# Reordering one slot of a bidirectional recurrence pipeline: gate projection before head outputs, first states before second states

### Which function is being tuned?

```python
def layer(x, cond, s0_h, s0_r, pos, p):
    ...
    h = rmsnorm(x, p["norm_mix"]) * (1.0 + sc_m) + sh_m
    y, S_a, S_b = token_mixers(h, p, s0_h, s0_r, pos)
    x = x + g_m * y
    h = rmsnorm(x, p["norm_ffn"]) * (1.0 + sc_f) + sh_f
    gate, up = jnp.split(h @ p["w_up"], 2, axis=-1)
    x = x + g_f * ((jax.nn.silu(gate) * up) @ p["w_down"])
    return x, S_a, S_b

def token_mixers(h, p, s0_h, s0_r, pos):
    qa, zf, zb, ia, ga, qb, kb, vb, gb = jnp.split(h @ p["w_in"], IN_OFFSETS, axis=-1)
    lg_f, k_f = hgrn_gate(zf, p["lb"][0])   # log f and k = (1 - lb) sigmoid(-z)
    lg_b, k_b = hgrn_gate(zb, p["lb"][1])
    o_a, S_a = bidirectional_scan(heads(silu(qa)), k_f, k_b, heads(ia), lg_f, lg_b, s0_h)
    o_a = head_norm(o_a, p["hgrn_norm"], center=False) * silu(ga)
    ...                                     # qh, kh: retention heads, with 2-D rope on latent tokens
    o_b, S_b = bidirectional_scan(qh, kh, kh, heads(vb), gam_f, gam_b, s0_r)
    o_b = head_norm(o_b, p["ret_norm"], center=True) * silu(gb)
    return concatenate([o_a, o_b], -1) @ p["w_out"], S_a, S_b

# in each chunk:  A = (q k^T with decay, masked);  o = A v + (q exp(bcum)) S
#                 S = exp(b_last) S + (k exp(b_last - bcum))^T v
```

### Which lines change?

Order of TensorE's work in one slot, before and after (items in brackets):

- before: two projections [t]; transposes [t-6]; q projection [t]; outputs [t-7]; rope products [t]; sums [t-6]; output gate projection `g` [t-7]; scores [t-6]; transposes [t-2]; values [t-1]; `ss` [t-7]; sums [t-2]; ada.
- after: two projections [t]; transposes [t-6]; transposes [t-2]; q projection [t]; `g` projection [t-7]; outputs [t-7]; rope products [t]; sums [t-2]; sums [t-6]; scores [t-6]; values [t-1]; `ss` [t-7]; ada.

VectorE, before: gates of both directions [t-1]; decay sums; `end` [t-8]; q or rope products [t]; chain [t-6]; `sgg` product [t-7]; masks [t-6]; Qm [t-1]; centred values [t-1]; chain [t-2]. After: gate of direction 0; `end`; gate of direction 1; decay sums; q or rope products; `sgg` product; chain [t-2]; chain [t-6]; Qm; masks; centred values. ScalarE takes the keys of [t-2] right after those of [t-6], and the square of the outputs (`sqh`) after the `sgg` sigmoid and the logarithms of [t]. The rope temporaries become two sets that alternate by block; the second lies in buffers of the HGRN2 gates.

```diff
@@ slot_groups: the order of the PSUM banks @@
     if w.second is not None:
         g.append((("t3", l, w.second), "A"))
-    if w.proj is not None:
-        if kind == 0:
-            g.append((("q", l, w.proj), "AD"))
-        elif rope:
-            g += [(("rk", l, w.proj), "D"), (("rq", l, w.proj), "D")]
+    if w.first is not None:
+        g.append((("t2", l, w.first), "A"))
+    if w.proj is not None and kind == 0:
+        g.append((("q", l, w.proj), "AD"))
     if w.out is not None:
         g.append((("g", l, w.out), "AD"))
+    if w.proj is not None and kind == 1 and rope:
+        g += [(("rk", l, w.proj), "D"), (("rq", l, w.proj), "D")]
     if w.second is not None and item(w.second)[0] == 1:
         g.append((("a", l, w.second), "D"))
-    if w.first is not None:
-        g.append((("t2", l, w.first), "A"))
@@ build_program @@
-        tq, tk = RH[:, 20480:20992], RH[:, 20992:21504]
-        aq, ak, bq, bk = SG[1], QSB[1], LN[0], LN[1]
+        ret_tmp = [(RH[:, 20480:20992], RH[:, 20992:21504], SG[1], QSB[1], LN[0], LN[1]),
+                   (RH[:, 28672:29184], RH[:, 29184:29696], BB[0], BB[1], EP[0], EP[1])]
@@ tensor_program, slot @@
                     transposes(l, w.second, 3)
-                if w.proj is not None:
-                    if kind == 0:
-                        project(hw[:, 0, :, :], hb, ("q", l, j))
-                if w.out is not None:
-                    outputs(l, w.out)
...
-                if w.second is not None:
-                    state_sums(l, w.second, 3)
+                if w.first is not None:
+                    transposes(l, w.first, 2)
+                if w.proj is not None and kind == 0:
+                    project(hw[:, 0, :, :], hb, ("q", l, j))
                 if w.out is not None:
...
                     project(gw[k4], hT[:, :, b4 * TB:(b4 + 1) * TB], ("g", l, w.out))
+                    outputs(l, w.out)
+                if w.proj is not None and kind == 1 and b > 0:
+                    tq, tk = ret_tmp[i % 2][:2]
...
+                if w.first is not None:
+                    state_sums(l, w.first, 2)
+                if w.second is not None:
+                    state_sums(l, w.second, 3)
                 if w.second is not None:
                     scores(l, w.second)
-                if w.first is not None:
-                    transposes(l, w.first, 2)
...
-                if w.first is not None:
-                    state_sums(l, w.first, 2)
@@ scalar_program, slot @@
-                        if t % 5 == 0:
+                        tq, tk = ret_tmp[i % 2][:2]
+                        if i == 0:
                             aw.wait_ge(s["k"], C("k", (l, j - 1, 1)))
-                        elif ORDER1[l][i - 1] > 0:
-                            aw.wait_ge(s["pj_full"], C("pj_full", ("rq", l, j - 1)))
+                        elif i == 1:
+                            aw.wait_ge(s["Qm"], C("Qm", (l, j - 2, 1)))
+                            aw.wait_ge(s["Km"], C("Km", (l, j - 2, 1)))
                         else:
-                            aw.wait_ge(s["qr"], C("qr", (l, j - 1)))
+                            aw.wait_ge(s["qr"], C("qr", (l, j - 2)))
...
                     keys_out(l, w.second, 3)
+                if w.first is not None:
+                    keys_out(l, w.first, 2)
...
-                    aw.wait_ge(s["o"], C("o", (l, w.out)))
-                    if p4 is not None:
-                        aw.wait_ge(s["pj_full"], C("pj_full", ("ss",) + p4))
-                    ac.activation(out=sqh[:, :], in_=pO[:, :], func=AF.Square).then_inc(s["sqh"], 1)
...
                         ac.activation(out=LN[d], in_=SG[d], func=AF.Ln, scale=sm(O_OML + o_),
                                       bias=sm(O_LB + o_)).then_inc(s["ln"], 1)
+                if w.out is not None:
+                    aw.wait_ge(s["o"], C("o", (l, w.out)))
+                    if p4 is not None:
+                        aw.wait_ge(s["pj_full"], C("pj_full", ("ss",) + p4))
+                    ac.activation(out=sqh[:, :], in_=pO[:, :], func=AF.Square).then_inc(s["sqh"], 1)
...
-                if w.first is not None:
-                    keys_out(l, w.first, 2)
@@ vector_program, slot (gates takes one direction d; end is the former block of w.end) @@
-                if w.gate is not None and item(w.gate)[0] == 0:
-                    gates(l, w.gate)
+                if hgrn_gate:
+                    gates(l, w.gate, 0)
+                if w.end is not None:
+                    end(l, w.end)
+                if hgrn_gate:
+                    gates(l, w.gate, 1)
...
-                        if n > 0:
-                            vw.wait_ge(s["qr"], n)
+                        if n > 1:
+                            vw.wait_ge(s["qr"], n - 1)
+                        if i == 1:
+                            vw.wait_ge(s["Km"], C("Km", (l, j - 2, 1)))
...
-                if w.second is not None:
-                    chain(l, w.second, 3)
                 if w.out is not None:
...
                     ve.tensor_tensor(out=sgg[:, :], in0=pg[:, :], in1=sgg[:, :], op=ALU.mult).then_inc(s["pj_dve"], 1)
+                if w.proj is not None and rope_now:
+                    for g, dst in (("rk", bk), ("rq", bq)):
...
+                if w.first is not None:
+                    chain(l, w.first, 2)
                 if w.second is not None:
-                    masks(l, w.second)
+                    chain(l, w.second, 3)
...
+                if w.second is not None:
+                    masks(l, w.second)
                 if w.gate is not None and item(w.gate)[0] == 1 and item(w.gate)[1] % 2 == 0:
                     centred_values(l, w.gate)
-                if w.first is not None:
-                    chain(l, w.first, 2)
```

More of the change, by code:

```diff
@@ L276, in count_events @@
                         C.add("gx%d" % stage, (l, j))
-                for stage, j in ((3, w.second), (2, w.first)):
+                for stage, j in ((2, w.first), (3, w.second)):
                     if j is None:
@@ L799, in slot @@
                     project(gw[k4], hT[:, :, b4 * TB:(b4 + 1) * TB], ("g", l, w.out))
+                    outputs(l, w.out)
+                if w.proj is not None and kind == 1 and b > 0:
+                    tq, tk = ret_tmp[i % 2][:2]
+                    for g, src in (("k", tk), ("q", tq)):
+                        pw.wait_ge(s["pj_act"], C("pj_act", (g, l, j)))
+                        po = wait_bank(("r" + g, l, j))
+                        pe.matmul(po[:, :], lhsT=rmat[:, :], rhs=src, start=True, stop=True).then_inc(s["pj_full"], 1)
+                if w.first is not None:
+                    state_sums(l, w.first, 2)
+                if w.second is not None:
+                    state_sums(l, w.second, 3)
                 if w.second is not None:
                     scores(l, w.second)
-                if w.first is not None:
-                    transposes(l, w.first, 2)
                 if w.gate is not None and item(w.gate)[1] % 2 == 0:
@@ L1294, in decay_sums, with gates @@
                                  op=ALU.add).then_inc(s["ga%d" % stage], 1)
-            def gates(l, j):
+            def gates(l, j, d):
                 kind, h, i = item(j)
                 b = ORDER1[l][i]
[L1300 to L1321, removed]
@@ new lines, in gates @@
+                lnf, bb = (LN[d], BB[d]) if d == 0 else (rev(LN[d]), rev(BB[d]))
+                k = (l, j, d)
+                vw.wait_ge(s["ln"], C("ln", k))
+                if (l, j) in prev_hgrn:
+                    vw.wait_ge(s["Km"], C("Km", prev_hgrn[(l, j)] + (d,)))
+                ve.tensor_tensor_scan(out=bb, data0=cs(C_M64, 512), data1=lnf, initial=0.0, op0=ALU.mult,
+                                      op1=ALU.add).then_inc(s["scan"], 1)
+                vw.wait_ge(s["scan"], C("scan", k))
@@ new lines, in gates @@
+                m = mA[:, d, 8 * b:8 * b + 8]
+                ve.tensor_copy(out=m, in_=c3(BB[d])[:, :, 31 + d]).then_inc(s["mid"], 1)
+                vw.wait_ge(s["mid"], C("mid", k))
+                ve.tensor_tensor(out=c3(BB[d]), in0=c3(BB[d]), in1=m.unsqueeze(2).to_broadcast([128, 8, 64]),
+                                 op=ALU.subtract).then_inc(s["dd"], 1)
+                vw.wait_ge(s["dd"], C("dd", k))
+                e0 = epos(8 * b)
+                lp, np_ = (l, j // 5 - 2) if j >= 10 else (l - 1, 6)
@@ L1323, in slot @@
+                if b == 0 and lp >= 0:
+                    vw.wait_ge(s["so2"], C("so2", (lp, 5 * np_ + ORDER1[lp].index(0))))
+                    vw.wait_ge(s["so3"], C("so3", (lp, 5 * np_ + ORDER2[lp].index(0))))
+                ve.tensor_copy(out=eA[:, d, e0:e0 + 8], in_=c3(BB[d])[:, :, 63 - 63 * d]).then_inc(s["end"], 1)
             def slot(l, t):
                 w = Slot(t)
-                if w.gate is not None and item(w.gate)[0] == 0:
-                    gates(l, w.gate)
+                hgrn_gate = w.gate is not None and item(w.gate)[0] == 0
```

(28 more changed lines are left out.)

### What does the profiler show before the change?

One profiled execution on the slowest core, in us unless ns is written; L12 is line 12 of the kernel. 1 busy time (PEld: TensorE's weight loads), 2 busy tenths in 40 slices (PEclk: granted clock), 3 DMA queues, 4 the chain that ended last, 5 costly groups with the idle time before them and its releaser, 6 DMA issues.

```text
span 3356.4 us, 46467 instructions; the slowest of 8 cores (3306.6 to 3356.4 us)
## 1 busy us (share of the span) xinstructions
PE 2506.8 (75%) x14453; PEld 1269.3 (38%) x14712; DVE 1585.5 (47%) x2950; ACT 1289.1 (38%) x2046; POOL 838.5 (25%) x789
## 2 busy tenths in 40 slices
PE   1467566675657799899986756767565779999997
PEld 0235234352333344344434523435233334444443
DVE  1477676676742222232218767666664222223221
ACT  4644445445443222232235444544444322213221
POOL 0154545545430000000005454543543000000000
PEclk9889788897868899999998977878777889999997
DMA  7464353352323555556534223223212355555553
GB/s 155 93 113 80 63 101 77 77 101 62 69 78 107 179 183 160 176 157 196 163 117 83 50 49 68 51 60 61 45 35 74 112 176 190 157 184 156 179 166 100
DMA packets 132286, 377.60 MB, mean 113 GB/s; under 512 B 11728, under 2 KB 34512, under 8 KB 130128
## 3 DMA queue, kind: packets, MB, share of 16 engines
q1 hardware_dynamic: 111168, 291.78, 27.6%
q0 software_dynamic: 20880, 82.85, 14.9%
HBM read 421.76 MB, written 74.45 MB: 148 GB/s over the span
## 4 chain that ended last, share of the span: by engine, by line
PE 56%; DVE 16%; issue 10%; ACT 9%; DMA 6%; POOL 1%; DVEq 1%; SPq 1%; ACTq 0%; another core or an unknown queue 0%; POOLq 0%
PE pj L630 45%; DVE u_s L1243 4%; PE pj L658 3%; DVE rh_s L1306 3%; DVE rh_s L1312 2%; DVE mid_s L1310 2%; PE pO L760 2%; DMA rr_s<-xT 1%; PE pA L644 1%; PE pO L749 1%; DVE och_s L1337 1%; ACT rh_s L1029 1%; DMA rh_s<-w_up_b 1%; ACT rh_s L1038 1%; ACT hT_s L922 1%
## 5 line engine op out<-in xcount | busy, mean ns | idle before, releaser
L630 PE MATMUL pj<-hT_s,rh_s 128*128 128x512 bf16 x3450 | 782.2, 387 | 67.1 <-DMA rh_s<-w_up_b 34.0
L630 PEld LDWEIGHTS pj<-hT_s,rh_s 128*128 128x128 bf16 x3520 | 349.3, 99 | 497.3 <-issue 108.2
L1487 DVE TENSOR_TENSOR rh_s<-pj,u_s 128x512 bf16<-128x512 f32 x220 | 152.2, 692 | 629.5 <-PE pj L630 548.5
L630 PE MATMUL pj<-rh_s 128*128 128x512 bf16 x1727 | 398.5, 385 | 3.6 <-DVE rh_s L1487 1.9
L1131 ACT ACTIVATE u_s<-pj 128x512 f32<-128x512 f32 x220 | 130.8, 594 | 514.0 <-PE pj L630 508.0
L630 PE MATMUL pj<-hT_s,hw_s 128*128 128x512 bf16 x932 | 257.8, 432 | 42.1 <-ACT rh_s L996 23.8
L1243 DVE SCALAR_TENSOR_TENSOR u_s<-u_s,g_s,pP 128x128 f32<-128x128 f32 x624 | 216.3, 347 | 87.1 <-PE pP L693 23.0
L630 PEld LDWEIGHTS pj<-rh_s 128*128 128x128 bf16 x1760 | 173.4, 99 | 215.6 <-issue 29.7
L630 PE MATMUL pj<-hT_s,gw_s 128*128 128x512 bf16 x595 | 195.7, 481 | 7.5 <-issue 7.0
L1411 DVE SCALAR_TENSOR_TENSOR rr_s<-pj,small_s,rr_s 128x512 f32<-128x512 f32 x96 | 72.1, 751 | 267.5 <-PE pj L630 258.9
L630 PE MATMUL pj<-hT_s,rr_s 128*128 128x512 bf16 x618 | 177.1, 444 | 22.5 <-DVE small_s L1167 17.6
(11 more groups left out here) (165 smaller groups left out, 3986.5 us busy)
## 6 DMA issues: line engine op xcount, KB each, us to landing
rh_s<-w_up_b SPq DMA_DIRECT2D x220, 512.0 KB, 3.7
rh_s<-w_down_b SPq DMA_DIRECT2D x80, 704.0 KB, 4.1
w_up_b<-w_up POOLq DMA_DIRECT2D x44, 512.0 KB, 7.7
tn_s<-ada_w POOLq DMA_DIRECT2D x40, 512.0 KB, 5.9
rh_s<-w_out_b SPq DMA_DIRECT2D x40, 512.0 KB, 4.2
rr_s<-xT SPq DMA_DIRECT2D x8, 2048.0 KB, 11.4
ro_s<-rope SPq DMA_DIRECT2D x32, 512.0 KB, 5.3
w_down_b<-w_down POOLq DMA_DIRECT2D x16, 704.0 KB, 9.1
```

What stands on the lines that cost most here:

```text
L630: i = pe.matmul(po[:, :], lhsT=w[:, kc, :], rhs=src[:, kc, :], start=(kc == 0), stop=(kc == nk - 1))
L1487: ve.tensor_tensor(out=act[:, j, :], in0=pu[:, :], in1=gate[j % 2], op=ALU.mult).then_inc(s["pj_dve"], 1)
```

### How fast was the old version?

| quantity | before |
| --- | --- |
| median of 3 runs (range) | 3352.24 us (3348.24 to 3617.05) |
| profiled execution | 3357.41 us, span of its slowest core 3356.4 us |
| spans of the 8 cores | 3306.6 to 3356.4 us |
| busy share PE / DVE / ACT / POOL | 75% / 47% / 38% / 25% |
| 240 to 1160 us (slots of layer 0): PE / DVE / ACT / POOL busy | 613.04 / 557.16 / 394.81 / 371.90 us of 920 |
| 1900 to 2640 us (slots of layer 1): PE / DVE / ACT / POOL busy | 476.52 / 470.24 / 350.02 / 337.96 us of 740 |
| 1160 to 1900 us (FFN of layer 0): PE busy | 665.16 us of 740 |
| 2640 to 3356 us (FFN of layer 1): PE busy | 652.28 us of 716 |
| granted TensorE clock in these four stretches, in order as listed | 0.83, 0.80, 0.95, 0.94 |

### What did the forecast say?

The prediction took a ring through three engines to bound HGRN2 gate slots, with VectorE's own work the limit afterwards. Gains of 112 us in gate slots and 30 us in retention-gate slots gave 3352 - 142 = 3210 us, between 3130 and 3310.

### Faster or slower?

The edit cost 5.4% of the run time.

The change made the kernel slower: 3513.58 us in the profiled execution against 3357.41 before, a ratio of 1.0535 over the executions compared (95% interval 1.033 to 1.074). In some executions of every kernel here the cores of one die or of both ran at a lower granted clock and took longer; these are left out, except that experiment 2 shows the waits of a core of the other die from such an execution.

What follows compares the result with a forecast made beforehand.

Steps and rivals of the forecast that it cites:

- the waits for VectorE's product which frees `pO`: In the layers' slots, TensorE's waits of 105.8 us in layer 1 and 99.4 us in layer 0 would mostly go.
- slots with HGRN2 gates would shrink: Of 22.6 us in a slot computing HGRN2 gates, 2.8 us gained in each of 40 slots, 112 us.
- VectorE's own work of 16 to 18 us becomes the limit of a gate slot: In HGRN2 gate slots, with no instruction added, VectorE's work, estimated at 16 to 18 us, would replace the three-engine ring.
- some 40 slots with a retention gate gain 0.8 us each: In retention-gate slots, where waits are shorter, 0.8 us gained in each of some 40, 30 us.
- The rival that I named: In 80 slots, early transposes and chains in a row lose 1 us each, giving 3430 us; slower by over 2%: chance 0.05.
- transposes waiting early for GpSimd's keys: First states' transposes, early in TensorE's order, wait for the previous slot's keys; priced with the chains at 1 us a slot.
- two chains in a row: On VectorE, both chains stand ahead of Qm and masks; priced together with the early transposes at 1 us a slot.

Runs made afterwards that it cites:

- experiment 2: The changed kernel with the second states' sums and chain ahead of the first states', still back to back on both engines: 3470.29 to 3475.14 us, ratio to before 1.0383.

### Why was the prediction wrong?

**The direction.** I forecast 3210 us, faster, and it took 3513.58. The main cause is one part of the change: the first states' sums (TensorE's products into the PSUM buffer `pP`) and VectorE's chain on them (the recurrence that adds them up) were pulled from the end of the slot to its middle, ahead of the second states' sums and chain. With only these put back, and all the rest of the reordering kept, the kernel took 3264.70 us. So this part costs 248.9 us, and the rest gains 2.4% on the kernel before.

**What was right.** That the waits for VectorE's product which frees `pO`, the bank of the outputs, would go: TensorE's wait for it fell from 213.0 to 10.8 us in the whole kernel. In part, that slots with HGRN2 gates would shrink: I counted 2.8 us each. The slot that I had read went from 22.6 to 18.5 us, but the 30 of them that lie between two such products gained only 15 us together, 0.5 each. With sums and chains put back they gained 113 us, 3.8 each. That kernel, at 3264.70 us, even lies within the range that I gave for the change as a whole, 3130 to 3310, in part by luck: its 36 slots with retention gates still lost 42 us where I had put a gain.

**The step that failed.** I wrote that no instruction is added, so that VectorE's own work of 16 to 18 us becomes the limit of a gate slot, and that some 40 slots with a retention gate gain 0.8 us each. I summed VectorE's instructions and took their order as free. It is not: both chains stand in one queue that runs in program order, and others wait for what stands behind them. The 36 slots with retention gates lost 182 us, 5 each, where I had put a gain of 0.8; of these, ten in each layer went from 15.2 to 22.2 and from 15.6 to 24.5 us, 159 us in all. Nor was the sum of VectorE's work itself fixed: the same 2950 instructions took 1585.5 us before, 1660.6 in the changed kernel and 1593.0 with sums and chains put back.

**What the order costs, in steps.** Both sums go to the same buffer, `pP`, so the second sums cannot be made before VectorE has read the first. In the kernel before, gate projection, scores, transposes and values stood between the two and covered this; after, they stand back to back, and TensorE waits 379.2 us. The wait could be read in the code (`state_sums` waits for the chain before it), and I did not look for it. With a half of `pP` for each direction, which fits only if the sums of the odd HGRN2 chunks are left out, this wait was gone and the kernel took 3415.68 us, 98 less. With VectorE then running the second chain ahead of the first, 3334.58, 81 less. With the first chain behind masks, Qm and centred values as well, 3295.06, 40 less. The last 30 us to 3264.70 stay open. The sizes hold in this order of undoing; for a single one alone they can differ: second sums and chain first, but still back to back in one buffer, took 3470.29 us, and the second sums moved behind scores and values 3477.75, each only some 40 us less than 3513.58.

**Why the second chain is the urgent one.** That it is worth having first is measured, 81 us with halves of `pP`; the reason is read from code and timelines. The outputs of the next slot need its result, and also the masks that stand behind it. The first chain's result is wanted only by a copy on GpSimd in the next slot; at the end of a slot, it fills VectorE's time while GpSimd and ScalarE finish the norm. In front, it delays all that follows by its 1.7 to 3.5 us. GpSimd's norm product, queued behind its copy of the second states, is not the link: with it moved ahead of that copy in slots with a retention gate, VectorE's wait for that product fell from 62.5 to 24.5 us and the time only from 3415.68 to 3410.89.

**The rival that I named.** I saw two risks: transposes waiting early for GpSimd's keys, and two chains in a row. I priced them together at 1 us a slot. The first did not come about as I said it: no wait of the transposes for GpSimd is among TensorE's large ones, but they wait 74.4 us for VectorE's rope products and 45.5 us for ScalarE's sigmoid, which free their bank. The second, with the sums that go with the chains, was the cause, at some 244 us between the `pO` products, 3 us a slot, and I gave a slower kernel a chance of 0.05.

**Still open.** The rest of the reordering is itself dearer in those ten retention slots (19.0 and 19.7 us against 15.2 and 15.6 before). In the one that I read, the second chain starts 3.9 us into the slot before, 15.9 after, and 9.8 with sums and chains put back, so about half of its delay stays. Early transposes that wait for a bank (2.85 us there) and the gate projection ahead of the outputs (2.94 us) are what the trace shows; no run took them apart.

### What carries over to other kernels?

A sum of busy times bounds a slot from below, but does not price its order: for each operation that is moved ahead in an in-order queue, list what now stands behind it and who waits for that. Put first what the next engine needs soonest, and last what has a whole slot of slack. Before putting two producers of one buffer back to back, look for the reader between them: moving apart again the two sums that share a buffer, together with their chains, gave back 248.9 us here.

### What did the runs show of the hardware?

An addition of 128 x 8 elements on VectorE (L1295, median 168 ns) took 3.27 us at 2208.48 us of the changed kernel:

```profile
2208.23 2.49 POOL L1643 TENSOR_TENSOR rr_s<-rh_s 128x512 bf16<-128x512 f32 x2
...
2208.48 3.27 DVE L1295 TENSOR_TENSOR g_s<-mid_s,end_s 128x8 f32<-128x8 f32 x1
...
2210.68 1.03 POOL L1622 TENSOR_TENSOR rr_s<-u_s,um_s 128x512 bf16<-128x512 f32 x1
```

It ends at 2211.75, with the last of these three GpSimd instructions (2211.71). VectorE's 80 scans, which also read two operands in SBUF, took 1.29 us on average before and 1.97 us after, 54 us more in all; in the changed kernel, the 12 that ran with no GpSimd operation beside them took 1.21 us on average, the other 68 took 2.10 us. The Trainium skill, "SBUF — State Buffer", section "Who interferes with whom", says that a VectorE instruction with two SBUF inputs contends with a GpSimd instruction that reads SBUF; the trace agrees, the addition ending only when GpSimd was done. So an order of work also decides which operations of the two engines meet.

TensorE's granted clock in the slots of layer 0 was 0.84 in the kernel before (160 to 1122 us, TensorE busy 652.65 of 962 us), 0.78 in the changed kernel (160 to 1214 us, busy 682.36 of 1054 us) and 0.83 with sums and chains put back (160 to 1092 us, busy 667.14 of 932 us). Eight products of 128 x 512 took 1.89 us in some slots and 3.57 in others, which are its two levels, 2.4 and 1.2 GHz. In the whole kernel the same products kept TensorE busy for 2506.8 us before and 2551.5 after, so part of the work itself became dearer. What lowered the clock was not tested by itself.
